# Linear attention's score products in 32x32 diagonal blocks instead of 128x128 tiles, with the seven levels side by side in 224 columns, and a new order of work in the mixers

**Profile.** The page is one execution under the profiler, slowest core; times in us unless marked ns, Lnnn a source line. Parts: engine busy times, 40 slices in busy tenths (PEclk is TensorE's granted clock), DMA queues, the critical chain, the costliest instruction groups (busy, mean ns, idle before and its releaser), DMA issues.

```text
span 2762.3 us, 32433 instructions
## 1 busy us (share of the span) xinstructions
PE 2515.9 (91%) x12361; PEld 2014.9 (73%) x12361; DVE 2080.6 (75%) x2252; ACT 1462.3 (53%) x1534; POOL 18.0 (1%) x29
## 2 busy tenths in 40 slices
PE   7998799977876999999999999999888999978998
PEld 3646577766455888888888888876777887868787
DVE  7886886676775898989898998996766554875554
ACT  2413333433143777777777777764545444544543
POOL 0000000000100000000000000000000000000000
PEclk9997899999887999999999999999999999988999
DMA  8461257743142999999999999995213553503452
GB/s 285 142 191 40 98 206 275 251 157 122 63 153 74 370 354 361 349 355 362 356 361 375 361 361 359 354 345 170 89 47 107 179 187 102 183 1 107 138 183 92
DMA packets 274342, 598.12 MB, mean 217 GB/s; under 512 B 28721, under 2 KB 37247, under 8 KB 273025
## 3 DMA queue, kind: packets, MB, share of 16 engines
q1 hardware_dynamic: 252144, 580.30, 59.1%
q10 hardware_dynamic: 22034, 15.67, 2.0%
HBM read 594.87 MB, written 1.06 MB: 216 GB/s over the span
## 4 chain that ended last, share of the span: by engine, by line
PE 68%; DVE 24%; ACT 4%; issue 2%; DMA 1%; ACTq 1%; DVEq 0%; POOLq 0%
PE PS L215 65%; DVE WL L171 5%; PE PS L237 3%; DVE AR L171 2%; ACT WH L207 2%; DVE MOD L171 2%; DVE WF L171 1%; DVE MW L171 1%; DVE HF L171 1%; DVE H L171 1%; DVE SMALL L182 1%; DVE HTR L171 1%; DVE X L171 1%; DVE H L176 1%; ACT AR L207 1%
## 5 line engine op out<-in xcount | busy, mean ns | idle before, releaser
L171 DVE TENSOR_TENSOR WL<-RG,WH 128x1024 fp32r<-128x1024 f32 (+1 forms) x558 | 919.4, 1648 | 359.6 <-ACT WH L207 325.8
L207 ACT ACTIVATE WH<-RG 128x1024 fp32r<-128x1024 f32 (+1 forms) x558 | 781.8, 1401 | 615.8 <-PE PS L215 562.5
L215 PE MATMUL PS<-WH,HTR 128*128 128x512 f32 (+2 forms) x2856 | 834.3, 390 | 40.5 <-DVE HTR L171 14.2
L215 PEld LDWEIGHTS PS<-WH,HTR 128*128 128x128 f32 x2856 | 538.7, 190 | 153.7 <-DVE HTR L171 15.6
L215 PE MATMUL PS<-WL,HTR 128*128 128x512 f32 (+2 forms) x1428 | 497.1, 387 | 1.0 <-DVE WL L171 0.9
L215 PE MATMUL PS<-WH,ATR 128*128 128x512 f32 x1624 | 455.5, 392 | 17.8 <-DVE WL L171 9.8
L215 PEld LDWEIGHTS PS<-WH,ATR 128*128 128x128 f32 x1624 | 304.7, 189 | 82.3 <-DVE WL L171 16.3
L215 PE MATMUL PS<-MW,HTR 128*128 128x512 f32 x1332 | 330.1, 395 | 1.2 <-DVE MW L171 0.7
L215 PEld LDWEIGHTS PS<-WL,HTR 128*128 128x128 f32 x1428 | 271.5, 190 | 54.8 <-DVE WL L171 2.0
L215 PEld LDWEIGHTS PS<-MW,HTR 128*128 128x128 f32 x1332 | 244.5, 188 | 55.6 <-DVE MW L171 6.8
L171 DVE TENSOR_TENSOR MW<-RG,MW 128x2048 fp32r<-128x2048 f32 x112 | 256.8, 2293 | 12.0 <-DVE ATR L171 0.5
(11 more groups left out here) (230 smaller groups left out, 2013.6 us busy)
## 6 DMA issues: line engine op xcount, KB each, us to landing
RG<-in_moe_w_gate SPq DMA_DIRECT2D x112, 1024.0 KB, 5.7
RG<-in_moe_w_up SPq DMA_DIRECT2D x112, 1024.0 KB, 6.0
RG<-in_moe_w_down SPq DMA_DIRECT2D x112, 1024.0 KB, 6.2
RG<-in_w_ff SPq DMA_DIRECT2D x64, 1024.0 KB, 5.1
RG<-in_mod_w SPq DMA_DIRECT2D x48, 1024.0 KB, 5.2
RG<-in_w_in SPq DMA_DIRECT2D x34, 1024.0 KB, 5.9
RG<-in_w_out SPq DMA_DIRECT2D x16, 1024.0 KB, 5.1
RG<-in_ffn_w_gate SPq DMA_DIRECT2D x14, 1024.0 KB, 5.2
```

The lines of the kernel that those rows point to most:

```text
L171: return self.did(lambda: self.e.tensor_tensor(o, a, b, op))
L207: return self.did(lambda: self.e.activation(o, a, f, bias=bias, scale=scale))
L215: return self.did(lambda: self.e.matmul(o, l, r, start=start, stop=stop))
```

**Starting point.**

| what | value |
|---|---|
| time, median of 3 runs | 2761.65 us (2755.59 to 2763.31) |
| span of the profiled execution | 2762.3 us |
| TensorE busy | 2515.9 us (91%), 12361 matmuls |
| VectorE busy | 2080.6 us (75%) |
| ScalarE busy | 1462.3 us (53%) |
| GpSimd busy | 18.0 us (1%) |
| granted TensorE clock, slices 1 to 12 of 40 | 9 9 9 7 8 9 9 9 9 9 8 8 tenths |
| moved by DMA, the same slices | 285 142 191 40 98 206 275 251 157 122 63 153 GB/s |

**Task.**

```python
GLA_CHUNK = 64          # 256 tokens = 4 chunks

def _gla_group(q, k, v, g_out, a_low, w_alpha_up, b_alpha, head_gain):
    log_alpha = jax.nn.log_sigmoid((a_low @ w_alpha_up + b_alpha).astype(f32)) / GLA_GATE_TAU
    ...
    bc = jnp.cumsum(heads(log_alpha, GLA_HEAD_K), axis=3)
    causal = jnp.tril(jnp.ones((GLA_CHUNK, GLA_CHUNK), dtype=bool))

    def chunk_step(state, inp):
        q_c, k_c, v_c, b_c = inp
        o_inter = jnp.einsum('bhik,bhkv->bhiv', q_c * jnp.exp(b_c), state)
        diff = b_c[:, :, :, None, :] - b_c[:, :, None, :, :]
        decay = jnp.exp(jnp.where(causal[:, :, None], diff, -jnp.inf))
        scores = jnp.einsum('bhik,bhjk,bhijk->bhij', q_c, k_c, decay)
        o_intra = jnp.einsum('bhij,bhjv->bhiv', scores, v_c)
        b_last = b_c[:, :, -1:, :]
        k_dec = k_c * jnp.exp(b_last - b_c)
        new_state = jnp.exp(b_last[:, :, 0, :])[..., None] * state + jnp.einsum('bhjk,bhjv->bhkv', k_dec, v_c)
        return new_state, o_inter + o_intra
    ...
    o = _rms_norm(o, head_gain.reshape(GLA_HEADS, GLA_HEAD_V)).reshape(bsz, seq, GLA_WIDTH)
    return (o * jax.nn.silu(g_out.astype(f32))).astype(q.dtype)

def first_block(x, c, mod_w, mod_b, ...):
    for layer in range(DEPTH):
        mod = c_act @ mod_w[layer] + mod_b[layer]
        ...
        u, q, k, v, g_out, a_low = jnp.split(h @ w_in[layer], IN_SPLITS, axis=-1)
        y_s5 = _s5_group(u, ...)
        y_gla = _gla_group(q, k, v, g_out, a_low, ...)
        y = jnp.concatenate([y_s5, y_gla], axis=-1) @ w_out[layer]
        ...
```

**Change tried.** The score products are made only for 32x32 blocks. For levels 1 to 5 and the diagonal these are the four blocks on the diagonal of a 128x128 tile; for level 0 the blocks with keys from block b and queries from block b|1, of which the mask keeps those with even b. The seven levels of one token half stand side by side in 7 x 32 = 224 columns, both halves of one head in 448 columns of one PSUM bank. A head takes 56 products of 64x32 by 64x32 in place of 14 of 64x128 by 64x128. VectorE masks one head's 448 columns at once, sums six levels into SRA and adds level 0 for odd blocks into SRB. The output product with v is cut into tiles of 32 or 64 key rows by 32 query columns. The part of earlier chunks is made ahead of it, over a product with a row of zeros that opens the accumulation in the whole bank. The signal that lets the next head pair's levels begin comes from the second head's scores (`sc01`), where it was the fourth group's (`sc03`). All orders of the mixers are new, except GpSimd's; of these lines only TensorE's are shown.

```diff
--- before.py
+++ after.py
@@ -33,7 +33,7 @@
...
 
 K_ID, K_J, K_MASK = 0, 128, 256
-K_IOTA = K_MASK + 7 * 128
+K_IOTA = K_MASK + 7 * 32
 K_OH = K_IOTA + 256
 K_ROPE = K_OH + 384
...
@@ -42,7 +42,8 @@
...
 K_QM = K_UP + 128
 K_HM = K_QM + 4
-K_N = K_HM + 2
+K_ODD = K_HM + 2
+K_N = K_ODD + 1
 
 
...
@@ -59,11 +60,14 @@
...
     c[r, K_J + 127 - r] = 1.0
     j, i = np.meshgrid(r, r, indexing="ij")
-    for lev in range(NLEV):
+    jb, ib = np.meshgrid(r % 32, np.arange(32), indexing="ij")
+    c[:, K_MASK:K_MASK + 32] = r[:, None] // 32 % 2 == 0
+    for lev in range(1, NLEV):
         s = 32 >> lev
-        m = (j // (2 * s) == i // (2 * s)) & (j // s % 2 == 0) & (i // s % 2 == 1)
-        c[:, K_MASK + lev * 128:K_MASK + (lev + 1) * 128] = m
-    c[:, K_MASK + 6 * 128:K_MASK + 7 * 128] = j == i
+        m = (jb // (2 * s) == ib // (2 * s)) & (jb // s % 2 == 0) & (ib // s % 2 == 1)
+        c[:, K_MASK + lev * 32:K_MASK + (lev + 1) * 32] = m
+    c[:, K_MASK + 6 * 32:K_MASK + 7 * 32] = jb == ib
+    c[:, K_ODD] = r // 32 % 2 == 1
     c[:, K_IOTA:K_IOTA + 256] = np.arange(256)
     c[t5_buckets(np.arange(384) - 255), K_OH + np.arange(384)] = 1.0
...
@@ -385,14 +389,14 @@
-    ("mixers0", "pe"): "mgmmsmsgmgmggmmmmsmggsmmsssmssssssmggmggsssssggssggsgmmssggsggsggggg",
+    ("mixers0", "pe"): "gsmmmsmmsssssssssssssssssssgmgmmmmggmggmmmgggggmmssssggggmgm",
-    ("mixers1", "pe"): "sgmmsmsssgmsgsgsggmgssmssmmggssssggsssggsgssggmsmggmgmgggmggsgsmm",
+    ("mixers1", "pe"): "gsmmmsmmsssssssssssssgsssgssggsggmmmssmmsmmgggggsmmmggggg",
...
@@ -851,13 +855,12 @@
...
         QB = WF[:, 5632:6656].rearrange("p (o c n) -> p o c n", o=2, c=2)
         KD = two(WF[:, 6656:7168])
-        SR = WF[:, 7168:7424].rearrange("p (o n) -> p o n", o=2)
+        SRA, SRB = (WF[:, 7168 + 128 * i:7296 + 128 * i].rearrange("p (h t n) -> p h t n", h=2, t=2) for i in range(2))
         STT = WF[:, 7424:8192].rearrange("p (s c n) -> p s c n", s=3, c=2)
-        SMX = MOD[:, 5120:6016]
+        SMX = MOD[:, 5120:6016].rearrange("p (h t l n) -> p h t l n", h=2, t=2, l=7)
         H4 = H[:, :, 512:1024].rearrange("p t (h n) -> p t h n", h=4)
         GSC = WF[:, 0:1024].rearrange("p (t h n) -> p t h n", t=2, h=4)
 
-        TH = [(t, hh) for t in range(2) for hh in range(2)]
         gla_pe, gla_v, gla_a, gla_g = signal("gla_pe"), signal("gla_v"), signal("gla_a"), signal("gla_g")
 
...
@@ -895,54 +898,63 @@
...
                       PR1[r0:r0 + 64, ch // 2, 1024 + c * 256:1280 + c * 256], True, True).then_inc(gla_pe, f"st{ch}{c}")
             for c in range(2):
-                def scores(i):
-                    t, hh = TH[i]
-                    p0 = hh * 64
-                    if i or c:
-                        pe.wait_ge(gla_v, l, f"m{c if i else 0}{(i - 1) % 4}")
-                    for lev in range(7):
-                        o = PS[:, 1, lev * 128:(lev + 1) * 128] if lev < 4 else PS[:, 2, (lev - 4) * 128:(lev - 3) * 128]
-                        kk = KE[p0:p0 + 64, lev, tok(t)] if lev < 6 else kT[p0:p0 + 64, c, tok(t)]
-                        qq = QE[p0:p0 + 64, lev, tok(t)] if lev < 6 else qT[p0:p0 + 64, c, tok(t)]
-                        x = pe.mm(o, kk, qq, True, True)
-                    x.then_inc(gla_pe, f"sc{c}{i}")
-
-                def out(i):
-                    t, hh = TH[i]
-                    p0 = hh * 64
-                    oo = PS[:, 0, t * 256 + hh * 128:t * 256 + (hh + 1) * 128]
-                    pe.wait_ge(gla_v, l, f"SR{c}{i}")
-                    x = pe.mm(oo, SR[:, hh], PR1[:, t, 1024 + (2 * c + hh) * 128:1152 + (2 * c + hh) * 128], True, False)
-                    for o in range(2):
-                        ch = 2 * t + o
-                        if ch:
-                            if i:
-                                pe.wait_ge(gla_pe, l, f"o{c}{i - 1}")
-                            x = pe.mm(oo, QB[p0:p0 + 64, o, c, tok(t)], STT[p0:p0 + 64, ch - 1, c, :], False, o == 1)
-                    x.then_inc(gla_pe, f"o{c}{i}")
+                def scores(hh):
+                    r = slice(hh * 64, hh * 64 + 64)
+                    for t in range(2):
+                        for lev in range(7):
+                            kk = KE[r, lev] if lev < 6 else kT[r, c]
+                            qq = QE[r, lev] if lev < 6 else qT[r, c]
+                            for b in range(4):
+                                j, i = t * 128 + 32 * b, t * 128 + 32 * (b if lev else b | 1)
+                                o = (t * 7 + lev) * 32
+                                x = pe.mm(PS[32 * b:32 * b + 32, 1 + hh, o:o + 32], kk[:, j:j + 32], qq[:, i:i + 32], True, True)
+                    x.then_inc(gla_pe, f"sc{c}{hh}")
+
+                def place(t, hh):
+                    return PS[:, 0, t * 256 + hh * 128:t * 256 + (hh + 1) * 128]
+
+                def before():
+                    pe.mm(PS[:, 0, :], KC[0:1, K_ID + 1:K_ID + 129], KC[0:1, 0:512], True, False)
+                    for hh in range(2):
+                        r = slice(hh * 64, hh * 64 + 64)
+                        if hh:
+                            pe.wait_ge(gla_pe, l, f"b{c}0")
+                        for ch in range(1, 4):
+                            t, o = ch // 2, ch % 2
+                            x = pe.mm(place(t, hh), QB[r, o, c, tok(t)], STT[r, ch - 1, c, :], False, False)
+                        x.then_inc(gla_pe, f"b{c}{hh}")
+
+                def within(hh):
+                    for t in range(2):
+                        cols = slice(1024 + (2 * c + hh) * 128, 1152 + (2 * c + hh) * 128)
+                        for b in range(4):
+                            o = place(t, hh)[32 * b:32 * b + 32]
+                            r = slice(32 * (b & 2), 32 * (b & 2) + (64 if b % 2 else 32))
+                            x = pe.mm(o, (SRB if b % 2 else SRA)[r, hh, t, :], PR1[r, t, cols], False, (hh, t) == (1, 1))
+                    x.then_inc(gla_pe, f"o{c}{hh}")
 
                 yield
...
                 pe.wait_ge(gla_g, l, f"KE{c}5")
                 if c:
+                    pe.wait_ge(gla_v, l, "m00")
+                scores(0)
+                yield
+                if c:
+                    pe.wait_ge(gla_v, l, "m01")
+                scores(1)
+                yield
+                if c:
                     pe.wait_ge(gla_a, l, "H0")
-                yield
-                scores(0)
-                yield
-                scores(1)
-                yield
-                out(0)
-                yield
-                scores(2)
-                yield
-                out(1)
-                yield
-                scores(3)
-                yield
-                out(2)
-                yield
-                out(3)
+                before()
+                yield
+                pe.wait_ge(gla_pe, l, f"b{c}1")
+                pe.wait_ge(gla_v, l, f"SR{c}0")
+                within(0)
+                yield
+                pe.wait_ge(gla_v, l, f"SR{c}1")
+                within(1)
 
         def v_gla(v, l):
...
@@ -1005,7 +1017,7 @@
...
                 if c:
                     yield
-                    v.wait_ge(gla_pe, l, "sc03")
+                    v.wait_ge(gla_pe, l, "sc01")
                 level(0)
                 level(1)
...
@@ -1019,18 +1031,17 @@
...
                 yield
                 late(5)
-                for i in range(4):
-                    yield
-                    v.wait_ge(gla_pe, l, f"sc{c}{i}")
-                    v.tt(SMX[:, 0:512], PS[:, 1, :], KC[:, K_MASK:K_MASK + 512], MUL)
-                    v.tt(SMX[:, 512:896], PS[:, 2, 0:384], KC[:, K_MASK + 512:K_MASK + 896], MUL).then_inc(gla_v, f"m{c}{i}")
-                    if i >= 2:
-                        yield
-                        v.wait_ge(gla_pe, l, f"o{c}{i - 2}")
-                    elif c:
-                        yield
-                        v.wait_ge(gla_pe, l, f"o0{i + 2}")
-                    v.red(SR[:, i % 2], SMX.rearrange("p (l i) -> p i l", l=7), ADD).then_inc(gla_v, f"SR{c}{i}")
+                for hh in range(2):
+                    yield
+                    v.wait_ge(gla_pe, l, f"sc{c}{hh}")
+                    x = SMX[:, hh].rearrange("p t l n -> p t (l n)")
+                    mask = KC[:, K_MASK:K_MASK + 224].unsqueeze(1).broadcast_to([128, 2, 224])
+                    v.tt(x, PS[:, 1 + hh, 0:448].rearrange("p (t n) -> p t n", t=2), mask, MUL).then_inc(gla_v, f"m{c}{hh}")
+                    if c:
+                        v.wait_ge(gla_pe, l, f"o0{hh}")
+                    v.red(SRA[:, hh], SMX[:, hh, :, 1:7, :].rearrange("p t l n -> p t n l"), ADD)
+                    v.stt(SRB[:, hh], SRA[:, hh], KC[:, K_ODD:K_ODD + 1], SMX[:, hh, :, 0, :], MUL, ADD).then_inc(
+                        gla_v, f"SR{c}{hh}")
             yield
             v.wait_ge(gla_a, l, "H1")
...
@@ -1069,7 +1080,7 @@
...
                     a.act(tB[:, lev % 2], tA[:, lev % 2], ACT.Exp).then_inc(gla_a, f"e{c}{lev}")
```

(38 more changed lines are left out.)

**Forecast.** The prediction took TensorE's remaining work to limit the two mixer stages. It expected 12 us from layer 0 and 17 us from layer 1, 29 us together, giving 2732 us, range 2716 to 2752 us.

**Outcome.** Slower: a run takes 1.6% more time than it did.

The changed kernel takes 2803.33 us (2799.09 to 2808.24, 4 runs), the kernel before 2762.48 us in the runs beside it; the ratio is 1.0157, with a 95% interval of 1.0137 to 1.0178. The forecast was 2732 us.

The account below looks back on a forecast made before the run.

Parts of the forecast that it names:

- the main gain: Both mixer stages: the new order lets levels overlap TensorE's modulation products; 12 us expected from layer 0, 17 us from layer 1.
- The wait that was meant to be gone: Mixers: the second head pair's levels no longer wait for four rounds of scores and masks; no size of its own.
- 2 us a layer of extra cost: TensorE, mixers: output products, cut finer and with a bank-wide opening, give some 2 us of the saving back.
- The rival of the prediction: Mixers: 32x32 tiles run serially at 130 ns, 29 us a layer against 14.6; about 2775 us; chance of slower 0.03.
- 224 products at 29 ns: TensorE, mixers: new score products priced like S5's 256 products, 6.5 us a layer against 14.6, saving 8 us.
- old groups at the lower clock: TensorE, mixers: some earlier score groups ran over 3 us at the lower clock, adding about 3 us of saving a layer.
- VectorE's saving: VectorE, mixers: mask and sum fall from 23.8 to 6 us a layer, 18 us saved, partly hidden behind TensorE.
- What went past the mixers: Stages after the mixers: their weights are mostly loaded by then, so the saving should carry through to the end.

**Why the prediction was wrong.**

It forecast a gain of 29 us, and the kernel lost 41 us. The main cause is the new order of the mixers, which was meant to bring the gain: alone, on the old tiles, it costs 1.82%, which is more than the whole change. The second is the output products in tiles that alternate between 32 and 64 rows: with them the new tiles lose 0.71% under the old order, and with 64 rows throughout they gain 0.67%. In the changed kernel the two weigh about the same. Taken back alone, the order gives back 28.5 us and the alternating rows 32.1 us, and either way the kernel stays slower than before; only with both taken back is it faster.

**The order was counted as the main gain, and it is a loss.** The prediction said that the second head pair's levels could start beside the modulation products, and it expected 12 and 17 us from the two layers in that way. It has no term for what the new order puts ahead of the first scores, so that this stood at nothing. The new order put on the old tiles, with nothing else changed, took 2808.9 us, 1.82% more than the kernel before. The old order put back under the new tiles took 2774.8 us in place of 2803.3 us. In the changed kernel all of the loss lies ahead of the scores: from the stage's first matmul to the first score product it takes 88.9 us in place of 74.9 us in layer 0 and 91.3 us in place of 60.8 us in layer 1, 44.4 us in all (the sum before rounding). Every kernel with the new order in a layer shows that layer's long lead (86.9 to 88.9 us, 87.3 to 91.4 us) and every kernel with the old order the short one (72.7 to 74.9 us, 60.0 to 61.1 us), whatever its tiles. The old tiles under the new order lose another 5.9 us behind the first scores of layer 0.

The traces say what the 30.5 us of layer 1 are, each as the growth of the distance from the stage's first matmul. VectorE starts the S5 chain 11.1 us later (704.78 - 675.17 against 680.24 - 661.72): TensorE waits for ScalarE's copy of u, and then the 256 records of S5's input products (two records to a product) take 13.93 us at a granted clock of 0.50, which is 1.2 GHz, against 7.37 us at full clock. Another 5.5 us come because 48 records of S5's output products, 8.12 us, now stand ahead of GLA's transposes, where 8 records in 1.97 us did. 6.4 us come on ScalarE, where the exponentials of GLA stand behind a square of S5's output that waits for TensorE (VectorE's idle 6.69 us before 750.10). The last 7.5 us come from 16 records of modulation products, 7.03 us, placed right ahead of scores whose inputs were ready at 758.84 us. These four are read from the traces and were not each tried. One part was tried: ScalarE's 12 DMA issues, moved out of the way, gave 4.0 us in the trace and 2799.3 us, and the low clock stayed.

In layer 0 the lead grows by 14 us. VectorE's first subtractions for the levels start 16.8 us later after the stage's first matmul (201.38 - 122.72 against 182.53 - 120.71), and the rest of the lead gives 2.9 us back. Ahead of them GLA's state products are spread between 40 records of modulation products, for which VectorE waits 12.64 and 3.02 us; while it ran the S5 chain before that, TensorE stood idle for 9.70 and 2.79 us. This too is read from the traces alone.

**The wait that was meant to be gone wasn't.** This is the overlap that the forecast rested on. The prediction took the levels of the second pair to be held by the signal from the fourth group of scores. Their first subtractions were, but their exponentials stand on ScalarE behind its copy of the first pair's output, in both kernels. In the changed kernel VectorE subtracts at 775.34 us and then idles 12.44 us until ScalarE's copy at 787.88 us, which waits for the end of the output products.

**The output products were mis-sized.** The prediction gave them 2 us a layer of extra cost. With the bank-wide opening and the part of earlier chunks their rows add up to 27.0 us in layer 0 and 28.9 us in layer 1, where before it was 11.9 us and some 8 us: 15 and 20 us of extra cost, a part of it by the lower clock. The products with v alone take 34.4 us in both layers. With all of them in 64-row tiles, as many products of the same output, these take 7.5 us, and the kernel 2771.2 us in place of 2803.3 us, although VectorE has one more operation a head. At full clock 16 records fall from 2.72 to 0.64 us, 170 ns a record with alternating rows and 40 ns without. The Trainium skill states (TensorEngine Tiling (Array Packing), Key Properties) that changing the tiling mode, and not just the tile, drains the engine. The two figures are in line with it; that the time goes into draining, no row shows. A run with 32-row tiles alone was not made, so the alternation is the likely and not the proven part of it; that 32-row tiles as such are slow is unlikely, since S5's 256 records with 32 rows take 29 ns each (7.37 us).

**The rival of the prediction came true for the wrong products.** It feared that small score tiles would run one after another at 130 ns each. The score tiles ran at 10 to 14 ns a record in the long rows of layer 0, 5.7 us for the layer without gaps. That the forecast said 6.5 us is luck, two errors that cancel: it took S5's 256 records for 256 products, though they are 128, and priced 224 products at 29 ns, though they stand as 448 records. By its own price a record the scores would have taken 13 us, and only because a record cost half of it did the sum come near. The 3 us a layer for old groups at the lower clock were too much as well: against 1.82 us two groups took 3.35 and 2.94 us in layer 0 and one took 3.32 us in layer 1, 2.6 and 1.5 us. The rival's time of 2775 us doesn't follow from its prices either: 29 us against 14.6 us in each of two layers, with nothing else gained, is 2790 us. The output tiles were the ones that ran at the cost of whole products, 170 ns a record at full clock.

**VectorE's saving was right and bought little.** Mask and sums fell from 23.8 to 6.8 us a layer (forecast 6 us), but as the change made it, the part of the stage from the first scores on is only 3.4 and 2.1 us shorter than before (65.1 and 64.8 us). With the output products all in 64-row tiles it is 49.5 and 50.7 us under the new order, where the old tiles took 74.4 and 65.0 us, and 54.7 and 60.8 us under the old order, where they took 68.5 and 66.9 us. The new tiles with uniform rows and the old order take 2743.5 us, 0.67% less than the kernel before: this is the part of the forecast mechanism that is sound. How much of it is VectorE's and how much TensorE's was not tried.

**What went past the mixers was as expected:** the span behind the mixers of layer 1 is 2805.1 - 831.25 = 1973.9 us against 2762.3 - 789.41 = 1972.9 us. The delay of the mixers reached the end one to one.

**What to carry to other kernels.**

When an order of work changes, follow each engine's queue piece by piece up to the first product of interest, above all the engine that seems idle: a piece that waits there holds back everything behind it. Where small matmuls stand one behind the other, try them with the same number of rows throughout, padded with zeros, before alternating: here that gave 32.1 us. A kernel with two changes that pull apart needs both cross runs, since here the tiles alone and the order alone both lost, and the tiles with one repair won.

**What the runs showed of the hardware that was not expected.**

- Output tiles of 32 rows by 128 columns cost 170 ns a record at full clock and 282 ns at the lower one when tiles of 32 and 64 contraction rows alternate, and 40 and 60 ns when all have 64 (2.72/16, 9.03/32, 0.64/16, 1.93/32).
- Score tiles with 64 contraction rows and 32 by 32 outputs, spread in turn over the four quarters of the output partitions, ran at 10 ns a record, or 21 ns a product (1.16 us for 112 records, under the old order).
- In each kernel with both heads' 224 records in a row, a gap stands among them that the profile ascribes to no wait: 0.5 to 1.9 us at three of the four head pairs, and 4.46 us at the first head pair of layer 1 in the changed kernel, 4.52 us with 64-row output tiles and 4.23 us with the DMA issues moved. With other work between two groups of 112 it was 0 to 1.5 us. Its cause was not tried.
- From the first score to the end of layer 1's mixers the granted clock averages 0.59 of full in the changed kernel and 0.90 in the kernel before. With the new order on the old tiles it is 0.59 too, so that the low clock there comes with the order and not with the small score tiles; with the old order under the new tiles it is 0.72, and with the old order, the new tiles and 64-row output products 0.88. What it costs was not tried alone. The windows (us from and to, length, busy us and instructions of five engines, granted clock, DMA share, GB/s) of the kernel before, the changed kernel, and the new order on the old tiles:

```profile
722.00:790.00 68.00, 57.84 (x297) 36.61 (x298) 45.33 (x66) 13.21 (x21) 4.53 (x6) 0.90 0.31 106
...
766.00:832.00 66.00, 47.46 (x574) 21.83 (x573) 26.13 (x50) 10.89 (x18) 4.77 (x6) 0.59 0.17 58
...
768.00:834.00 66.00, 48.58 (x184) 34.52 (x183) 42.70 (x62) 10.46 (x18) 4.78 (x6) 0.59 0.17 59
```
